# Output-projection weights and x, read back beside attention in 256 KB pieces at fixed steps

**Trace summary.** One profiled execution on the slowest core, in us unless ns is written; L12 is line 12 of the kernel. 1 busy time (PEld: TensorE's weight loads), 2 busy tenths in 40 slices (PEclk: granted clock), 3 DMA queues, 4 the chain that ended last, 5 costly groups with the idle time before them and its releaser, 6 DMA issues.

```text
span 1912.5 us, 25490 instructions; the slowest of 8 cores (1895.1 to 1912.5 us)
## 1 busy us (share of the span) xinstructions
PE 1588.8 (83%) x7766; PEld 714.5 (37%) x7766; DVE 1069.2 (56%) x1965; ACT 880.4 (46%) x1263; POOL 510.9 (27%) x658
## 2 busy tenths in 40 slices
PE   1668668776887999999998777887788999999995
PEld 0343224333233344444443322334332444444442
DVE  6663658994453666565335257699734473242334
ACT  3635468776682432111124466787777431202123
POOL 4255505775111002232310310377710100000000
PEclk9878789998998999999999888899999999999997
DMA  9854614445427152323232840534531502223203
GB/s 172 224 143 115 81 37 85 106 88 84 102 66 147 36 111 45 67 48 86 67 87 105 178 92 0 113 82 91 86 90 45 118 15 45 55 45 78 45 1 132
DMA packets 91108, 163.14 MB, mean 85 GB/s; under 512 B 36336, under 2 KB 55408, under 8 KB 84704
## 3 DMA queue, kind: packets, MB, share of 16 engines
q0 software_dynamic: 37616, 76.11, 25.0%
q1 hardware_dynamic: 53360, 85.40, 13.8%
HBM read 195.55 MB, written 42.01 MB: 124 GB/s over the span
## 4 chain that ended last, share of the span: by engine, by line
PE 55%; DVE 17%; issue 9%; DMA 7%; POOL 5%; ACT 5%; SPq 0%; DVEq 0%; ACTq 0%; POOLq 0%
PE pp L1938 17%; PE pp L1914 16%; PE pp L1488 5%; PE pp L1509 4%; DMA Ur<-wada 4%; PE pp L1892 3%; DVE Qr L817 2%; PE pp L1597 2%; PE pp L1235 2%; DVE Xr L1698 2%; DVE Xr L1635 1%; DVE Xr L1619 1%; PE pp L633 1%; ACT Nr L627 1%; DVE Qr L1401 1%
## 5 line engine op out<-in xcount | busy, mean ns | idle before, releaser
L1522 ACT ACTIVATE Xr<-pp 128x1024 bf16<-128x1024 f32 x416 | 411.2, 1023 | 144.4 <-PE pp L1488 137.8
L1914 PE MATMUL pp<-Hr,Vr 128*128 128x512 bf16 x1536 | 341.5, 383 | 0.0
L1938 PE MATMUL pp<-Kr,Vr 128*128 128x512 bf16 x1536 | 338.0, 382 | 0.0
L1924 ACT ACTIVATE Vr<-pp 128x512 bf16<-128x512 f32 x192 | 114.3, 597 | 442.2 <-PE pp L1914 429.9
L1509 PE MATMUL pp<-Xr,Vr 128*128 128x512 bf16 (+1 forms) x896 | 262.2, 374 | 47.1 <-DVE Xr L1635 47.1
L1488 PE MATMUL pp<-Qr,Kr 128*128 128x512 bf16 (+1 forms) x896 | 258.2, 377 | 31.0 <-DVE Qr L1401 15.8
L1947 DVE SCALAR_TENSOR_TENSOR Xr<-pp,mod_sb,Xr 128x512 f32<-128x512 f32 x192 | 143.1, 750 | 161.7 <-PE pp L1938 160.8
L1914 PEld LDWEIGHTS pp<-Hr,Vr 128*128 128x128 bf16 x1536 | 151.1, 99 | 182.7 <-issue 6.0
L1938 PEld LDWEIGHTS pp<-Kr,Vr 128*128 128x128 bf16 x1536 | 150.8, 98 | 182.4 <-issue 4.7
L1930 DVE TENSOR_TENSOR Kr<-Vr 128x512 bf16<-128x512 bf16 x192 | 90.1, 477 | 192.9 <-ACT Vr L1924 192.8
L1235 PE MATMUL pp<-Hr,Xr 128*128 128x512 bf16 x480 | 130.7, 425 | 21.2 <-DVE Xr L1361 10.7
(11 more groups left out here) (215 smaller groups left out, 2036.8 us busy)
## 6 DMA issues: line engine op xcount, KB each, us to landing
Vr<-w POOLq DMA_DIRECT2D x32, 1024.0 KB, 10.4
Ur<-wada POOLq DMA_DIRECT2D x80, 256.0 KB, 4.2
Xr<-xT SPq DMA_DIRECT2D x6, 2048.0 KB, 13.7
Xr<-prm_dr SPq DMA_DIRECT2D x16, 512.0 KB, 4.3
Xr<-tab_dr SPq DMA_DIRECT2D x16, 384.0 KB, 5.0
xpark<-Xr SPq DMA_DIRECT2D x3, 2048.0 KB, 6.5
Xr<-xpark SPq DMA_DIRECT2D x3, 2048.0 KB, 10.3
yT<-Xr SPq DMA_DIRECT2D x3, 2048.0 KB, 6.3
```

The lines of the kernel that those rows point to most:

```text
L1522: act.activation(out=pT[i % 3], in_=PP[i % 2][:, :], func=AF.Exp, scale=UNITS[u][1]["sc"]).then_inc(*a_ex.mark((l, i)))
L1914: ins = pe.matmul(bank(b), lhsT=W1V[n % 4][:, c, m0:m0 + 128], rhs=Ht[:, c, g * 512:(g + 1) * 512], start=(c == 0), stop=(c == 7))
L1924: act.activation(out=rl[n % 4], in_=bank(PBANK["w1", l, q, g, j]), func=AF.Relu).then_inc(*a_rl.mark((l, q, g, j)))
L1938: ins = pe.matmul(bank(b), lhsT=W2V[2 + j // 4][:, j % 4, f * 128:(f + 1) * 128], rhs=aT[:, j, g * 512:(g + 1) * 512], start=(j == 0), sto ...
```

**Old kernel.**

| | before |
|---|---|
| time, median of 3 (lowest to highest) | 1918.27 us (1912.52 to 1922.95) |
| span of the profiled execution, slowest core | 1912.5 us |
| spans of the 8 cores | 1895.1 to 1912.5 us |
| TensorE matmuls busy | 1588.8 us, 83% |
| VectorE busy | 1069.2 us, 56% |
| ScalarE busy | 880.4 us, 46% |
| GpSimd busy | 510.9 us, 27% |
| TensorE's share of the chain that ended last | 55% |
| DMA's share of that chain | 7% |

**Computes.**

```python
def adaln(cond, p):
    return jax.nn.silu(cond.astype(F32)) @ p['w_ada'] + p['b_ada']

def layer(x, mod, p, lam_init, ctx, angs):
    sh1, sc1, g1, sh2, sc2, g2 = jnp.split(mod.astype(x.dtype), N_MOD, axis=-1)
    h = rmsnorm(x, p['norm1_g']) * (1.0 + sc1) + sh1
    mix, st = token_mixers(h, p, lam_init, ctx, angs)   # ends in: mixed @ p['w_out']
    x = x + g1 * mix
    h = rmsnorm(x, p['norm2_g']) * (1.0 + sc2) + sh2
    x = x + g2 * sq_relu_mlp(h, p)
    return x, st
```

**Modification.** The eight `w_out` tiles (256 KB each as they land) were issued by GpSimd as soon as the scores of step 127 were done; now tile f also waits for the values of step 137 + 8f. The first two parts of x (2 MB each) were one transfer each, issued when their space came free; now each is eight transfers of 256 KB, and piece c of part 0 also waits for step 150 + 5c, of part 1 for step 192 + 2c. The third part stays one transfer after the last step. The scheduler sees the new condition of the `w_out` tiles.

```diff
+def wo_step(f):
+
+    return LAST_LATENT + 10 + 8 * f
+
+
+def back_step(g, c):
+
+    return (150 + 5 * c) if g == 0 else (192 + 2 * c)
...
     for f in range(8):
-        put(("wo", f), "pool", 0.6, [("score", LAST_LATENT)], 3)
+        put(("wo", f), "pool", 0.6, [("pv", wo_step(f))], 3)
...
         elif op[0] == "wo":
             f = op[1]
-            for w in sPOOL.new((pe_sc, (l, LAST_LATENT))):
+            for w in sPOOL.new((pe_sc, (l, LAST_LATENT)), (pe_pv_c, (l, wo_step(f)))):
                 pool.wait_ge(*w)
             pool.dma_start(out=wo[f], in_=wout_d[l, f]).then_inc(*d_wo[f].mark(l))
...
             src = xT_d if l == 0 else xpark
-            sp.dma_start(out=Xt[:, g, :, :], in_=src[:, g, :, :]).then_inc(*d_x[g].mark(("re", l)))
+            if g == 2:
+                sp.dma_start(out=Xt[:, g, :, :], in_=src[:, g, :, :]).then_inc(*d_x[g].mark(("re", l)))
+                continue
+            for c in range(8):
+                for w in sSP.new((pe_pv_c, (l, back_step(g, c)))):
+                    sp.wait_ge(*w)
+                sp.dma_start(out=Xt[:, g, c, :], in_=src[:, g, c, :]).then_inc(*d_x[g].mark(("re", l) if c == 7 else ("re", l, c)))
```

**Effect.** New time over old: 0.9879, so faster.

| | before | after |
|---|---|---|
| time, median (of 3 before, of 7 after) | 1918.27 us | 1894.65 us |
| ratio, 95% interval | | 0.9879 (0.9856 to 0.9902) |
| span of the profiled execution, slowest core | 1912.5 us | 1893.6 us |
| spans of the 8 cores | 1895.1 to 1912.5 us | 1871.5 to 1893.6 us |
| TensorE / VectorE / ScalarE / GpSimd busy | 1588.8 / 1069.2 / 880.4 / 510.9 us | 1581.4 / 1072.0 / 880.9 / 510.4 us |

The kernel became 1.2% faster, 1918 x 0.0121 = 23 us. Ratios compare undisturbed executions alone; one die of the experiment with the order alone (cores 0 to 3) was slowed in its profile, so of that profile cores 4 to 7 are read.

A forecast was written before the change was run, and what follows sets the result against it. TensorE's program-order chain, standing still behind late modulation tiles, was taken to bound the kernel. 19 us of waits + 6 of slow matmuls - 5 given back = 20 us, so 1918 falls to 1898 us (1885 to 1912, 8 in 10).

The forecast's parts named there:

- The waits, forecast at 19.2 us: TensorE's waits for late modulation tiles behind transfer bursts in both layers' attention would vanish: 7.9 + 6.2 + 5.1 = 19.2 us.
- the three long waits: In attention: 7.87 us behind layer 0's output-projection burst, 6.18 us behind its first x transfer, 5.1 us in layer 1.
- Layer 1's single wait: TensorE's 5.1 us wait for a modulation tile in layer 1, put down to the output-projection burst.
- The matmuls at half clock behind the waits: Some five score pairs behind each of three waits take 1.01 us instead of 0.59: 2 us each, 6 us more gained.
- The price: Modulation tiles queuing behind single pieces, and the second x block falling on layer 0's last modulation tiles: 5 us given back.
- the same bytes in pieces: Transfers move unchanged bytes in pieces, each issued by a step TensorE has reached; none comes too late for the output projection.
- The rival: Pieces lengthen most of layer 0's last ten or so modulation tiles by 2 us each; 1928 us; slower by over 0.5%: 0.05.

**Why the prediction was right in its time, and where its terms were off.**

**The main cause.** TensorE works in a fixed order, and the modulation matmuls that stand among the attention steps wait for 256 KB weight tiles. Two bursts of other transfers made those tiles late: alone a tile landed in 3.7 us, behind the burst of output-projection tiles in 13.4 us, beside a 2 MB transfer of x in 13.1 us. With the transfers spread and the order of work left as it was, the kernel took 0.9891 of its time, 21 of the 23 us; TensorE's waits for these tiles ahead of the gate (from attention's first score matmul to the first matmul of the state-space mixer's gate) fell from 11.1 to 2.1 us in layer 0 and from 4.6 to 0.5 us in layer 1 (medians of the cores). With both bursts whole but moved to a stretch without modulation tiles the kernel took 0.9864, as good as with pieces.

**The time.** 1898 us was forecast and 1894.65 us measured, 20 us against 23 us of gain.

**The waits, forecast at 19.2 us: right for the core that was read, too large for the rest.** The forecast took the three long waits for modulation tiles on core 3, the slowest of the profile before, to vanish. There the waits ahead of the gate fell from 15.6 to 2.4 us in layer 0 and from 5.3 to 0.4 in layer 1, 18.1 us together. The median core lost 8.9 + 4.1 = 13.0 us, since the longest wait of layer 0 lay between 3.6 and 9.2 us from core to core. The metric is the slowest core, but which core that is changes from one execution to the next (cores 1, 7, 6 and 7 in four of the kernel before), so one core of one execution was a narrow base. Layer 1's single wait was put down to the burst of output-projection tiles, and that held: with x alone in pieces the layer's waits stayed at 4.2 us, with those tiles spread too they were 0.5.

**The matmuls at half clock behind the waits, forecast at 6 us: about half seen.** In layer 0 the median stretch to the gate fell by 12.4 us with 8.9 us of waits gone, 3.5 us more, and the granted clock of that stretch rose from 0.93 to 0.97 in the median. In layer 1 it fell by 4.3 us with 4.1 us of waits gone, so there nothing of the kind shows in the changed kernel; with the transfers spread under the old order it fell by 5.8 us. On core 3, the one that the forecast read, less came back than the waits: layer 0's stretch shrank by 11.2 us with 13.2 us of waits gone. Its stretches from the first score matmul to 440 us and from there to the gate (us; busy time and count of TensorE, its weight loads, VectorE, ScalarE and GpSimd; granted TensorE clock, DMA share, GB/s), before:

```profile
277.70:440.00 162.30, 131.09 (x847) 62.73 (x847) 136.71 (x299) 126.39 (x141) 103.86 (x157) 0.97 0.47 95
440.00:503.50 63.50, 43.27 (x250) 19.00 (x251) 20.82 (x44) 40.84 (x46) 25.47 (x39) 0.87 0.64 123
```

and after:

```profile
276.50:440.00 163.50, 135.17 (x824) 64.20 (x824) 132.87 (x288) 124.07 (x139) 100.42 (x152) 0.93 0.44 93
440.00:491.10 51.10, 41.26 (x274) 18.63 (x274) 25.49 (x54) 43.42 (x49) 26.42 (x38) 1.00 0.52 90
```

Where the long waits went, the clock rose from 0.87 to 1.00, as forecast; ahead of 440 us, where the change moves nothing, it was 0.93 instead of 0.97, which took part of the gain back. What set the lower clock there was not tried.

**The price, forecast at 5 us for tiles behind single pieces and for the second part of x on layer 0's last tiles: smaller.** Ahead of the gate 2.2 us of short waits are left in layer 0, and the falls above are already net of them. In layer 0's tail, behind the first gate matmul, where the pieces of the second x part meet the last modulation tiles, waits rose from 6.2 to 7.8 us in the median, and on core 3 tiles landed there in 5.3 us instead of 4.2 (medians). That the pieces raised the waits is not shown: with the new order of work alone and x read back whole they were 8.1 us too (cores 4 to 7).

**The step that was missing: the scheduler.** The prediction called the change the same bytes in pieces. But the scheduler's input changed too, and it wrote another order for layer 1's gate matmuls. With that order alone the kernel took 0.9979 of its time, some 4 us less, and the gate took 50.0 us instead of 55.9 from first to last matmul; 1.5 us of that came back behind it. Stretches from the first to the last gate matmul of layer 1, core 3 (columns as above), before:

```profile
1412.90:1455.00 42.10, 38.27 (x122) 11.15 (x120) 19.29 (x32) 32.69 (x43) 3.76 (x3) 1.00 0.00 1
1455.00:1470.00 15.00, 13.05 (x38) 4.14 (x37) 9.95 (x17) 8.45 (x10) 1.26 (x1) 0.78 0.00 0
```

and after:

```profile
1394.10:1445.00 50.90, 47.57 (x149) 13.90 (x147) 26.70 (x43) 39.80 (x51) 5.50 (x6) 1.00 0.23 51
```

In the old order TensorE waited 5.1 us in this stretch and its clock fell to 0.78 behind one wait; in the new one it waited 2.5 us at full clock. The rows also hold fewer matmuls after, 149 (47.6 us busy) against 160 (51.3 us), so part of the shorter gate is work that moved out of the stretch. Before, next to nothing was being moved in this stretch (DMA share 0.00), so this is no part of the burst's cost. That gain, not forecast, and the smaller price stood against waits and clock that were forecast too large for most cores: the forecast time came out this close by terms that offset each other, which is luck.

**The rival, in which the pieces delay layer 0's last tiles and add 30 us of new waits (1928 us),** did not come: on core 3 tiles took at most 6.8 us to land with 256 KB pieces between them, ahead of the gate and behind it. With two tiles in flight TensorE waited 0.6 us for them from 440 us to the gate; behind it the waits rose by the 1.6 us given above.

**What to carry to other kernels.**

A prefetch whose data is needed much later should not be issued as soon as its space is free, but where no small transfer that an in-order engine is about to need is under way; look up the landing times of the small transfers beside the large ones. Splitting the large one into pieces is one way, moving it whole into a quiet stretch did as well here. When a static scheduler sees the change, its new order is a second change: run it alone.

**What the runs showed of the hardware.**

A transfer issued by SyncE held up those issued by GpSimd nearly as much as GpSimd's own burst: a 256 KB tile landed in 13.1 or 11.8 us beside the former, in 13.4 us behind the latter, in 3.7 us alone. The Trainium skill, "DMA: Bandwidth & Descriptors", section "Issuing engines are not separate DMA queues", says that transfers of all issuing engines run on the same 16 DMA engines and interleave; these numbers agree. Going first did not help: the tile that took 13.1 us was issued 0.35 us ahead of the 2 MB transfer, which took 13.0 us itself, and landed about when it did.

The same bursts cost the cores different amounts: the longest wait ahead of layer 0's gate was 3.6 us on core 5 and 9.2 us on core 0 in one execution. What sets that was not tried.
